# Which rows of a down-projection share a partition: two neighbouring rows, or rows 128 apart

**Profiler page.** The page is one execution under the profiler, slowest core; times in us unless marked ns, Lnnn a source line. Parts: engine busy times, 40 slices in busy tenths (PEclk is TensorE's granted clock), DMA queues, the critical chain, the costliest instruction groups (busy, mean ns, idle before and its releaser), DMA issues.

```text
span 1280.6 us, 15668 instructions
## 1 busy us (share of the span) xinstructions
PE 1156.6 (90%) x5948; PEld 570.7 (45%) x5948; DVE 324.1 (25%) x592; ACT 174.4 (14%) x344; POOL 48.3 (4%) x95
## 2 busy tenths in 40 slices
PE   5999999999999999889897979798988989897987
PEld 2788756688543442424242424333232424242433
DVE  2379965433222021011101110201021011101133
ACT  2132232100210200200020001002000200020102
POOL 1122132000000000000000000000000000000000
PEclk9999999999998999999999999999999999999998
DMA  9998999985979999999999999999999999999994
GB/s 351 351 379 279 381 325 393 401 336 193 389 318 421 405 421 421 421 422 422 422 422 422 422 422 422 422 421 422 422 422 422 422 422 422 422 421 421 421 420 170
DMA packets 93439, 500.52 MB, mean 391 GB/s; under 512 B 11722, under 2 KB 13880, under 8 KB 42065
## 3 DMA queue, kind: packets, MB, share of 16 engines
q1 hardware_dynamic: 86544, 478.39, 91.8%
q0 software_dynamic: 6576, 21.42, 4.7%
q10 hardware_dynamic: 272, 0.09, 0.0%
HBM read 496.48 MB, written 3.38 MB: 390 GB/s over the span
## 4 chain that ended last, share of the span: by engine, by line
PE 68%; DMA 27%; ACT 2%; issue 1%; DVE 1%; SPq 1%; DVEq 0%
PE ps L983 27%; DMA ring<-in_w_d 23%; PE ps L474 11%; PE ps L1047 8%; PE ps L1149 4%; PE ps L936 3%; PE ps L800 2%; PE ps L853 2%; DMA ring<-in_w_ada 2%; DMA ring<-in_w_gu 2%; PE ps L408 2%; PE ps L885 1%; PE ps L439 1%; PE ps L648 1%; ACT oT L1426 1%
## 5 line engine op out<-in xcount | busy, mean ns | idle before, releaser
L983 PE MATMUL ps<-ring,zone 128*64 128x512 f32 x2000 | 438.9, 594 | 21.2 <-DMA ring<-in_w_gu 21.2
L1047 PE MATMUL ps<-ring,oT 128*64 128x512 f32 x1024 | 233.4, 602 | 64.2 <-DMA ring<-in_w_d 63.5
L983 PEld LDWEIGHTS ps<-ring,zone 128*64 128x64 f32 x2000 | 139.9, 137 | 316.5 <-issue 277.8
L1047 PEld LDWEIGHTS ps<-ring,oT 128*64 128x64 f32 x1024 | 69.9, 137 | 225.4 <-issue 124.0
L2000 DVE TENSOR_SCALAR zone<-ps 128x1024 f32<-128x1024 f32 x15 | 18.4, 1225 | 583.7 <-PE ps L983 583.6
L474 PE MATMUL ps<-hT,ring 128*128 128x264 f32 x640 | 148.0, 389 | 2.1 <-DVE hT L1577 1.8
L474 PEld LDWEIGHTS ps<-hT,ring 128*128 128x128 f32 x640 | 119.8, 190 | 29.1 <-issue 8.5
L1416 ACT ACTIVATE attn<-zone 128x1024 f32<-128x1024 f32 x15 | 15.9, 1057 | 455.6 <-DVE zone L2000 455.5
L2017 DVE TENSOR_TENSOR zone<-zone,ps 128x264 f32<-128x264 f32 x56 | 24.0, 429 | 136.6 <-PE ps L1149 136.6
L408 PE MATMUL ps<-ident,zone 128*128 128x128 f32 (+3 forms) x212 | 34.4, 287 | 15.1 <-DMA zone<-in_b_alpha 10.4
L936 PE MATMUL ps<-zone,tok 128*128 128x224 f32 x224 | 44.2, 356 | 0.0
(11 more groups left out here) (389 smaller groups left out, 767.2 us busy)
## 6 DMA issues: line engine op xcount, KB each, us to landing
ring<-in_w_gu SPq DMA_DIRECT2D x250, 1024.0 KB, 23.4
ring<-in_w_d SPq DMA_DIRECT2D x124, 1024.0 KB, 20.9
ring<-in_w_ada SPq DMA_DIRECT2D x12, 2048.0 KB, 12.9
ring<-in_w_in SPq DMA_DIRECT2D x9, 2048.0 KB, 13.9
ring<-in_cache_k SPq DMA_DIRECT2D x32, 256.0 KB, 7.9
ring<-in_cache_k POOLq DMA_DIRECT2D x32, 256.0 KB, 6.7
ring<-in_cache_v SPq DMA_DIRECT2D x32, 256.0 KB, 9.7
ring<-in_cache_v POOLq DMA_DIRECT2D x32, 256.0 KB, 8.2
```

The source lines that it names most:

```text
L983: ins = pe.matmul(ps[64 * j:64 * j + CAP, c, :], xg[:, k, 2 * par + j, :], rows, start=False, stop=(k == KT - 1), skip_group_check=True)
L1047: ins = pe.matmul(ps[64 * j:64 * j + CAP, 4 + c, :], hidT[:, k, j * CAP:(j + 1) * CAP], w[:, j, k % 2, c * 512:(c + 1) * 512], start=(k == ...
```

**Old kernel.**

| | before |
|---|---|
| time, median of 3 runs | 1283.65 us (1282.2 to 1283.91) |
| profiled execution, its own time | 1282.2 us |
| profiled execution, span | 1280.6 us |
| TensorE busy (PE) | 1156.6 us, 90% of the span |
| DMA moved | 500.52 MB, mean 391 GB/s |
| DMA packets | 93439; 42065 of them under 8 KB |
| w_d loads of 1024 KB | 124, median 20.9 us from issue to landing |
| granted TensorE clock, mean | 0.994 of full speed |

**Task.**

```python
def expert_ffn(xb, w_gu, b_gu, w_d, b_d):
    gu = xb @ w_gu + b_gu                       # (rows, 1024) @ (1024, 2048)
    gate, up = jnp.split(gu, 2, axis=-1)
    gate = jnp.minimum(gate, SWIGLU_LIMIT)
    up = jnp.clip(up, -SWIGLU_LIMIT, SWIGLU_LIMIT)
    glu = gate * jax.nn.sigmoid(SWIGLU_ALPHA * gate)
    return ((up + 1) * glu) @ w_d + b_d         # (rows, 1024) @ (1024, 1024)
```

**Change tried.** The rows of a w_d chunk are laid over the partitions in another way: partition p now holds rows p and 128 + p of the chunk's 256 rows. One load of 1 MiB becomes two blocks of 128 rows; each partition gets two pieces of 4 KB from places 512 KB apart, where it got one piece of 8 KB. The transposes take 128 neighbouring columns of `hid` instead of every second one, so the products stay paired with the right rows. The last chunks, which are loaded in halves, take 128 neighbouring rows of 4 KB for each half instead of every second row. Sizes, order and number of the loads, transposes and products are unchanged.

```diff
-            def hidden_columns(k):
-
-                return slice((k // 2) * 2 * P + k % 2, (k // 2 + 1) * 2 * P, 2)
-
             def turn_last_hidden(rnd, q, g):
...
-                    ins = transpose(ps[:, 6 + g, k * P:(k + 1) * P], hid[:, hidden_columns(4 * g + k)])
+                    ins = transpose(ps[:, 6 + g, k * P:(k + 1) * P], hid[:, (4 * g + k) * P:(4 * g + k + 1) * P])
...
             def turn_hidden(q, par, cold, first):
...
-                        ins = transpose(ps[:, 6 + g, k * P:(k + 1) * P], hid[:, hidden_columns(4 * g + k)])
+                        ins = transpose(ps[:, 6 + g, k * P:(k + 1) * P], hid[:, (4 * g + k) * P:(4 * g + k + 1) * P])
...
             gu = w_gu[0].rearrange("e (k p) c -> e p k c", p=P)
-            dn = w_d[0].rearrange("e (u p k) c -> e u p (k c)", p=P, k=2)
+            dn = w_d[0].rearrange("e (k p) c -> e p k c", p=P)
...
                         else:
-                            sp.dma_start(ring[:, slot, j * 2 * D:(j + 1) * 2 * D],
-                                         dn[bass.ds(pair * 2 + j, 1), i, :, :].rearrange("e p c -> (e p) c"))\
-                                .then_inc(landed[slot], 16)
+                            sp.dma_start(ring[:, slot, j * 2 * D:(j + 1) * 2 * D].rearrange("p (k c) -> p k c", k=2),
+                                         dn[bass.ds(pair * 2 + j, 1), :, 2 * i:2 * i + 2, :]
+                                         .rearrange("e p k c -> (e p) k c")).then_inc(landed[slot], 16)
...
                             sp.dma_start(ring[:, slot, (2 * j + kk) * D:(2 * j + kk + 1) * D],
-                                         dn[2 * (PAIRS - 1) + j, u, :, kk * D:(kk + 1) * D])\
+                                         w_d[0, 2 * (PAIRS - 1) + j, (2 * u + kk) * P:(2 * u + kk + 1) * P, :])\
                                 .then_inc(landed[slot] if kk == 1 else sig(f"late{2 * u}"), 16)
```

**Estimate beforehand.** The prediction took the rate of the DMA transfers to bound the expert stage; 1283.65 us plus about 4 us for w_d in 4 KB pieces, nothing for the transposes, gave about 1287.6 us, stated as 1287.5 us, range 1283 to 1294.

**Effect.** New time over old: 1.0076, so slower.

| | before | changed |
|---|---|---|
| time, median | 1282.93 us (4 runs, 1281.53 to 1283.91) | 1292.59 us (4 runs, 1291.59 to 1293.29) |
| ratio | 1 | 1.0076, 95% interval 1.0058 to 1.0093 |
| profiled execution, its own time | 1282.2 us | 1289.96 us |
| profiled execution, span | 1280.6 us | 1288.3 us |

A forecast was written before the change was run, and what follows sets the result against it.

The forecast's parts named there:

- the stage is bound by the transfers: Expert stage: only the transfer rate counts, DMA share 1.01 at 422 GB/s, TensorE with about 7.5 us slack per pair.
- the number of pieces is what counts, not their places or the row order: w_d loads: 128 pieces of 8 KB become 256 of 4 KB per chunk, no added bytes; loss taken as about 4 us.
- the other rival: Follow-up rival, w_d loads: SyncE is held issuing loads with 256 pieces, so transfers start late; no chance given.
- the price of a 4 KB piece: 130.0 MB of w_d: 2.2 us more at 419 GB/s or 6.7 more at 413; about 4 us taken.
- the prediction's own sum: Whole kernel: 1283.65 us plus 4 us for w_d in 4 KB pieces, about 1287.6 us.
- the transposes count for little: Turns of the hidden rows lose their stride of two; saving inside TensorE's slack except the last four or eight; counted nothing.
- The way to the other side: 4 KB pieces as fast as 8 KB, tail about a microsecond shorter: 1282.5 us; faster by over 0.2% had chance 0.08.

**Why the prediction had the direction right and the size too small.**

The main cause: the down-projection's weights went from pieces of 8 KB to pieces of 4 KB, and the DMA engines, which set the pace of the whole expert stage, move 4 KB pieces at 408 to 411 GB/s where they move 8 KB pieces at 421 to 422. The 130.0 MB that were cut took 308.1 us at 422 GB/s and take 317.1 us at 410: 9.0 us of the 9.7 us measured (1282.93 to 1292.59 us, 95% interval 7.4 to 11.9 us); at 408 GB/s it would be 10.6 us. Cutting the pieces alone, with the old rows and the old transposes kept, gave 1293.19 us.

- **Right: the stage is bound by the transfers.** The prediction said that only the rate of the transfers counts and that TensorE has about 7.5 us of slack in 60. The DMA share is 1.01 before and 1.02 after, TensorE is busy 52.52 us of 60 us before and 52.12 us after, and the time of one pair of experts grows with the transfers, from 59.63 to 60.22 us. TensorE's slack could not make up for the loss: it only waits longer for w_d (63.5 to 70.3 us over the run).
- **Right, though the prediction took it without a test: the number of pieces is what counts, not their places or the row order.** The packets grew by 15,871 with no more bytes. With two 4 KB pieces from neighbouring rows the time was 1293.19 us, and with each block of 512 KB loaded by itself 1291.90 us, both at 408 to 409 GB/s. A slower issue by SyncE, the other rival, is not the cause either: between 500 and 1100 us no kernel measured had fewer than 16 packets open at once on the 16 engines.
- **Mis-sized: the price of a 4 KB piece.** The prediction read it from two windows of the kernel before, as 419 GB/s (2.2 us more) and 413 GB/s (6.7 us more), and took about 4 us; the size measured 9.7 us. Both windows were the wrong ones for a price of 4 KB pieces. It took 1236 to 1248 us as the time when the last w_d chunks land, but those loads were issued from 1231.66 us on, behind loads still waiting in the queue, with a median of 20.3 us from issue to landing. Their first packet of 4 KB stands at 1247.7 us: the window was almost wholly one of 8 KB pieces. The other window, 240 to 270 us, began with 8 KB pieces of w_ada and ended with 8 KB pieces of w_gu. The kernel before has better ones beside them, with w_branch and w_o alone and with the last chunks almost alone (712 packets of 4 KB beside 43 of 8 KB):

```profile
248.00:258.00 10.00, 10.00 (x62) 6.18 (x61) 1.67 (x5) 0.39 (x1) 0.00 (x0) 1.00 1.03 411
...
1248.00:1256.00 8.00, 7.27 (x36) 3.12 (x38) 4.39 (x9) 3.20 (x5) 0.00 (x0) 1.00 1.02 409
```

At 410 GB/s, their mean, the prediction's own sum gives 9.0 us where it had 4, and so about 1292.7 us from its 1283.65 us; the measured median is 1292.59 us. The time lies inside the range given, 1283 to 1294 us, near its upper end. That is owed to the width of the range and not to the price, whose higher value of 6.7 us was still too low.
- **Right: the transposes count for little.** The prediction counted nothing for the stride that they lose. A transpose of `hid` in contiguous columns is cheaper (median 283 to 273 ns of TensorE), but in the steady stage that lies inside the slack. In the tail two groups of four went from 0.74 and 0.67 us to 0.66 and 0.59 us, 0.16 us together.
- **The way to the other side did not come about.** For a faster kernel the prediction needed 4 KB pieces as fast as 8 KB ones. The price is close to a constant for each piece: 2 KB pieces of w_d ran at 387 GB/s and took the kernel to 1310.17 us, and cutting the 262 MB of w_gu to 4 KB, with w_d left whole, took it to 1301.87 us.

The Trainium skill, "DMA: Bandwidth & Descriptors", section "Why small descriptors are slow (HBM only)", names as one of two causes a fixed overhead for each packet, of about 3 cycles beside one cycle for each 32 bytes. An estimate from that page for this change, taking each piece as a packet: 8 KB in one piece are 259 cycles, in two pieces 262, 1.2% or 3.6 us on 308.1 us. The runs show a fixed cost, but a larger one: 422 against 410 GB/s is 2.9% more time, about 9 ns for each piece, and the measurement decides.

The Trainium skill, "DMA: Bandwidth & Descriptors", section "Latency and other measured facts", reports for copies between HBM tensors that the rate depends on how far apart the rows of successive partitions lie: 207 GB/s in each direction at 512 KiB and 164 at 2 MiB, where 214 is full. In this change the two pieces of one partition lie 512 KB apart, while successive partitions lie 4 KB apart. With neighbouring pieces w_d moved at 408 GB/s and with whole blocks at 409, as in the changed kernel at 408, so no loss from the distance shows here.

**What to carry to other kernels.**

In a stage where the DMA engines never rest, count contiguous pieces as well as bytes: here each extra piece cost about 9 ns of one of 16 engines, so the same bytes took 2.9% longer in pieces of 4 KB than of 8 KB, and a layout that lets a partition take neighbouring rows of a row-major matrix in one piece avoids it; the order of rows within a contraction can be chosen for that, as long as both operands follow it; the strided transposes that it asks for stayed inside TensorE's slack here. When a price is read from a window of a trace, first make sure which transfers move in that window: a load moves when the queue comes to it, not when it is issued; here the last loads of w_d were issued from 1231.7 us on and their first packet stands at 1247.7 us.

**What the runs showed of the hardware beyond that.**

- The three rates fit one line. 16 engines at 422, 410 and 387 GB/s mean 310.6 ns for 8 KB, 159.8 ns for 4 KB and 84.7 ns for 2 KB; the slope between 8 and 4 KB is 150.8 ns for 4096 bytes, an estimate of 435 GB/s for pieces without a fixed cost, and what is left is 9.0 to 9.3 ns for each piece. The packets that started between 500 and 1100 us, 30,891 of 8 KB before against 20,345 of 8 KB and 20,480 of 4 KB after, give 9.3 ns too. The Trainium skill, "DMA: Bandwidth & Descriptors", section "Where 436 GB/s comes from", gives 435.2 GB/s as the ceiling of the SBUF ports; the estimate agrees.
- A piece counts wherever the cut is made. In the change the sources lie apart and each partition's destination is one run; with the cut at the destination alone, from one run of 8 KB in HBM, the trace has the same 109,310 packets, and the time was 1293.19 us against 1292.59 us.
- SyncE is held at the issue when the loads consist of more pieces: the median issue of a w_d load went from 0.333 us with 128 pieces to 2.157 us with 256, and the chain of waits then shows SPq at 13%. The size of the load is not all of it: with 128 pieces of 4 KB to a load, in twice as many loads, the median was 0.876 us. It looks like a bottleneck and is none: the engines stayed busy without a gap, and with w_gu cut instead the chain showed SPq at only 2% while the kernel was slower still.
- Weights of TensorE that are read with a stride of two load more slowly. The weight loads of the transposes in the expert stage, first the kernel before, then the changed one (ns, minimum/median/maximum):

```profile
L408 PEld LDWEIGHTS ps<-ident,zone x138: 133/209/219, 527.9 to 1216.3; 128*128 128x128 f32 x124, 8*128 8x128 f32 x14
```

```profile
L408 PEld LDWEIGHTS ps<-ident,zone x138: 133/140/145, 529.1 to 1224.0; 128*128 128x128 f32 x124, 8*128 8x128 f32 x14
```
